# At most three 1 MB weight loads under way, from block 24 on, in a decoder step bound by its weight stream

**Trace summary.** How to read it: one execution, slowest core, us unless ns; L and a number is a source line. 1 busy time by engine, 2 the same in 40 slices (tenths; PEclk the granted TensorE clock), 3 DMA queues, 4 the chain that set the end, 5 groups by cost and what they waited for, 6 DMA issues and landing times.

```text
span 444.6 us, 7195 instructions; the slowest of 8 cores (441.1 to 444.6 us)
## 1 busy us (share of the span) xinstructions
PE 370.8 (83%) x2321; PEld 271.9 (61%) x2321; DVE 296.7 (67%) x413; ACT 243.0 (55%) x300; POOL 34.8 (8%) x90
## 2 busy tenths in 40 slices
PE   1474999997865999989899986957956999999992
PEld 0132669855534777868676454744735878878781
DVE  0426569865517788887886545756748789889764
ACT  1104472763405688776873335515326897888842
POOL 8630006400000000000000000000000000000000
PEclk9985899998966999999999668969886999999997
DMA  7999999999999999999999999999999999999971
GB/s 196 322 334 330 343 340 334 342 318 324 349 339 331 345 338 343 340 331 342 335 334 346 344 337 345 332 341 334 332 342 344 341 338 340 338 335 342 337 248 48
DMA packets 20845, 144.18 MB, mean 324 GB/s; under 512 B 2381, under 2 KB 2637, under 8 KB 3785
## 3 DMA queue, kind: packets, MB, share of 16 engines
q1 hardware_dynamic: 20442, 142.82, 95.5%
q0 software_dynamic: 224, 0.66, 0.4%
q10 hardware_dynamic: 144, 0.26, 0.2%
HBM read 142.54 MB, written 1.18 MB: 323 GB/s over the span
## 4 chain that ended last, share of the span: by engine, by line
PE 43%; DMA 38%; DVE 9%; issue 4%; ACT 4%; SPq 1%; DVEq 0%; ACTq 0%
DMA raw<-in_stream 38%; PE psum L606 28%; DVE w_lo L1028 4%; PE psum L529 4%; PE psum L697 3%; PE psum L504 2%; ACT w_hi L809 2%; PE psum L516 2%; PE psum L621 1%; SPq L381 1%; PE psum L779 1%; DVE h L1115 1%; DVE h L1110 1%; DVE ft_lo L1122 1%; DVE h_lo L1122 0%
## 5 line engine op out<-in xcount | busy, mean ns | idle before, releaser
L1028 DVE TENSOR_TENSOR w_lo<-raw,w_hi 128x1024 fp32r<-128x1024 f32 x172 | 202.9, 1221 | 59.1 <-ACT w_hi L809 54.1
L809 ACT ACTIVATE w_hi<-raw 128x1024 fp32r<-128x1024 f32 x172 | 175.3, 1054 | 96.2 <-DMA raw<-in_stream 65.7
L606 PE MATMUL psum<-w_hi,h_hi 128*128 128x512 f32 x248 | 104.6, 422 | 29.6 <-DVE w_lo L1028 29.5
L606 PE MATMUL psum<-w_lo,h_hi 128*128 128x512 f32 x248 | 101.9, 411 | 0.0
L606 PE MATMUL psum<-w_hi,h_lo 128*128 128x512 f32 x248 | 101.2, 408 | 0.0
L606 PEld LDWEIGHTS psum<-w_hi,h_hi 128*128 128x128 f32 x248 | 49.6, 200 | 49.2 <-issue 38.9
L529 PE MATMUL psum<-raw,cT 128*32 128x256 f32 x720 | 54.2, 446 | 26.4 <-DMA raw<-in_stream 26.3
L606 PEld LDWEIGHTS psum<-w_hi,h_lo 128*128 128x128 f32 x248 | 49.6, 200 | 11.2
L529 PEld LDWEIGHTS psum<-raw,cT 128*32 128x32 f32 x720 | 23.9, 122 | 52.9 <-issue 44.2
L606 PEld LDWEIGHTS psum<-w_lo,h_hi 128*128 128x128 f32 x248 | 49.8, 201 | 9.8
L606 PE MATMUL psum<-w_hi,ft_hi 128*128 128x512 f32 x96 | 38.7, 403 | 3.9 <-DVE w_lo L1028 3.9
(11 more groups left out here) (137 smaller groups left out, 273.8 us busy)
## 6 DMA issues: line engine op xcount, KB each, us to landing
raw<-in_stream SPq DMA_DIRECT2D x133, 1024.0 KB, 28.5
raw<-in_stream SPq DMA_DIRECT2D x2, 512.0 KB, 27.6
x<-in_x SPq DMA_DIRECT2D x1, 512.0 KB, 9.4
ws_t<-in_ws_t SPq DMA_DIRECT2D x1, 512.0 KB, 25.9
w_pool<-in_w_pool SPq DMA_DIRECT2D x1, 256.0 KB, 23.7
out_y<-xn SPq DMA_DIRECT2D x1, 256.0 KB, 2.4
out_y<-xn ACTq DMA_DIRECT2D x1, 256.0 KB, 2.7
slot<-in_slot SPq DMA_DIRECT2D x1, 197.0 KB, 33.5
```

The costliest lines, as they stand in the source:

```text
L606: mm = nc.tensor.matmul(out[:, b, :], act[a][:, k0 + kk, :], w[c][:, piece * BANK:(piece + 1) * BANK], start=(first and kk == 0 and i == 0 ...
L809: sc.activation(w_hi[:, (2 * s + half) % HALVES, :], raw[:, n % RING, half * D:(half + 1) * D], ACT.Copy)\
L1028: dv.tensor_tensor(w_lo[:, buf, :], raw[:, n % RING, half * D:(half + 1) * D], w_hi[:, buf, :].bitcast(F32), ALU.subtract).then_inc(lo_rea ...
```

**Old kernel.**

| what | value |
|---|---|
| median of the timed runs | 447.98 us (2 runs) |
| the profiled execution's own time | 446.18 us |
| its span, slowest core (core 1) | 444.6 us |
| spans of the cores | 441.1 to 444.6 us |
| TensorE / DVE / ACT busy | 83% / 67% / 55% of the span |
| moved by DMA on that core | 144.18 MB, mean 324 GB/s |
| the weight stream | 133 loads of 1 MB and 2 of half, median 28.5 us from issue to landing |

**Reference program.**

```python
for l in range(DEPTH):                        # DEPTH = 2
    sh1, sc1, gt1, sh2, sc2, gt2 = adaln(c, w_ada[l], b_ada[l])   # silu(c) @ (1024 x 6144)
    h = rmsnorm(x, g_mix[l]) * (1 + sc1) + sh1
    if l % 2 == 0:   # [conv module | causal pooling], h @ (1024 x 1536) ... @ (1024 x 1024)
        out, ch, ph = even_mixer(h, ...)
    else:            # gated by a causal spatial product, h @ (1024 x 2048) ... @ (1024 x 1024)
        out, vrows = odd_mixer(h, ...)
    x = x + gt1 * out
    h = rmsnorm(x, g_ffn[l]) * (1 + sc2) + sh2
    f = jnp.square(jax.nn.relu(h @ w_ffn1[l])) @ w_ffn2[l]        # 1024 -> 4096 -> 1024
    x = x + gt2 * f
return rmsnorm(x, g_final), ...
```

**Modification.** From block 24 on, `slot_free` first waits until block n - 3 has landed, and then, as before, for the slot. So when block n goes out, at most n-2, n-1 and n are under way. Blocks 0 to 23 and all other loads are issued as before.

```diff
 RING = 11
 AHEAD = 3
+
+THIN_FROM, UNDER_WAY = 24, 3
 HALVES = 4
...
                 before = n - RING
                 if before < 0:
                     return
+                if n >= THIN_FROM:
+
+                    raw_landed(sp, n - UNDER_WAY)
                 if ORDER[before] in SPLIT_OF and ORDER[before][0] not in ("in_ab", "in_pool"):
                     parts_ready(sp, SPLIT_OF[ORDER[before]], 1)
                 else:
                     sp.wait_ge(block_used, before + 1)
```

**Estimate beforehand.** Stream arrival bounds the kernel, competing with matmuls. Refill, issue and throughput cost 0; landings come 1.5 us earlier: 446.2 - 1.5 = 444.7 us, or 446.5 us on the timed runs' scale; range 443.0 to 457 us.

**After the run.** Change in run time: -0.44%.

The changed kernel takes 445.0 us (median of 28 runs), the kernel before, timed beside it 27 times, 446.68 us. The ratio is 0.9956, with a 95% interval of 0.9944 to 0.9967: 1.7 to 2.0 us faster, clear of noise and within 2%. The profiled execution of the changed kernel took 445.16 us, its span 443.6 us on core 2.

What follows compares the result with a forecast made beforehand.

Steps and rivals of the forecast that it cites:

- Direction and size: Whole run: a gain of 0.5 to 3 us, computed as 1.5 us, from earlier stream landings; chance 0.45.
- residual spread: Stream from block 24: fastest engines pause until the 16 engines lie about 3.5 us apart instead of 5.
- The level: Whole run: 444.7 us from the profiled execution, 446.5 us on the scale of two timed runs with median 447.98.
- Issue, slots and what queues behind SP: SP's queue: 0.33 us per issue, later slot waits and y's store cost nothing, under cover of at least 17 us.
- Refill: Each new wait: from landing to the next block's first bytes 2.7 us, hidden under 6.2 us of queued work.
- about 3 us each: SP's queue in the next profile: 110 waits for the stream's own landings, each of about this length.
- The lag: End of the stream: landings up to 2.9 us later than the bytes moved would allow; about half, 1.5 us, gained.
- what one engine leaves the others take: Full stream: paused engines cost no throughput, as the remaining ones get 10 to 20% faster; cost 0.
- 3% of idle engines: Small-loss rival, full stream: 1.5 us pauses by turns, a third stays lost, 3.4 us more, 451.4 us; chance 0.14.
- the second rival: From SP's wait to first bytes takes over 6.2 us, all engines stand still; 457 or 466 us; chance 0.16.
- Core 1's last stream wait: Core 1's chain of waits in the next profile: ends before 327 us, against 327.05 us before.
- The first rival: Whole stream: slow engines are slow by themselves, fast ones just pause; no gain, 448.0 us; chance 0.22.

Runs made afterwards that it cites:

- the drained queue: Kernel before the change, but SP issues block 66 only when block 65 has landed, so the queue runs empty once; 451.14 us (one run).

**Why the prediction was right, and where its steps missed.**

**Direction and size.** Forecast was a gain of 1.5 us from landings that come earlier; measured 1.7 us between the medians, and 1.5 us on the average core. 445.0 us lies in the range of 443.0 to 457.0. That the two sizes agree so closely is luck: 1.5 us was the middle between nothing and 2.9, not a result. The prediction's own residual spread, 3.5 of 5 us, would have left 2.0 of the 2.9 us of lag and a gain of 0.9.

**The level.** The 446.5 us took the median of two runs, 447.98, as its scale; 27 runs put it at 446.68. The 1.8 us that was added for it was scatter: 444.7 us, the sum against the profiled execution's own time, was closer to the 445.0 measured.

**Issue, slots and what queues behind SP cost nothing:** held. All 110 new waits held SP up, y's store still waited 15.6 us for its data, and the issues of 1 to 3 us that came all through the run before are gone from 80 us on. In 5 places SP still waited for a slot too, 18.0 us in total, all of it before 100 us.

**Refill.** 2.7 us was taken from the earlier trace rows; one block under way showed 2.0 to 2.6, the drained queue 2.0. Choosing SP's own rows over POOL's stores was right. The longest waits of SP, 15.1 us, belong to the first waits, while the deep queue of blocks 0 to 23 runs off; "about 3 us each" holds for the mean of 309.6 / 110 = 2.8.

**The lag.** Taken as 2.9 us from the earlier trace rows, 3.0 by all cores. Its fall, put at half, was 1.2 us in the one profile and 1.6 in the other. Part of that fall is fast engines that end later, so it is not the gain; block 132 shows the gain directly, 1.4 us. The spread was to settle at about 3.5 us; the 16 parts of a block land over 2.4 to 2.8 us from block 24 on. Block 98, the last modulation block ahead of the second feed-forward part, is used at 325.9 us before and at 325.4 and 325.0 us in the two profiles with three, means of the cores; the sign fits, single executions give no more.

**The step that failed** is the one on throughput: "what one engine leaves the others take". It was read from the tail and stated in general. With three under way it held (337 and 339 GB/s at a share of 1.00, and no 3% of idle engines either, which the computed 1.5 us pause in each period would have made; with a refill of 2.0 us it is shorter, and with the waits on a quarter of the blocks the lag stayed at 1.9 us, so few pauses are needed). Where the queue was cut late, from block 120, it failed: 325 GB/s at 0.97. With two it failed: 7.4% where 2% was the most expected. And with it the condition of the second rival: the point was put at a refill above what is left under way, 6.2 us for three. For two that would be 3.09 us, which the refill stays under, and the loss is there all the same. For two, refill plus what the engines are apart is 2.0 + 1.4 = 3.4 us, over the 3.09. For three the same sum is 2.0 + 2.5 = 4.5 us, under 6.2, and yet the engines come no further apart: three has less room than the prediction's sum gives it, and why is open.

**A sign that did not come.** Core 1's last stream wait was to end before 327 us. In the new execution it ends at 431.86 us; three pieces of its chain:

```profile
404.85 9.58 DMA raw<-in_stream
414.55 9.63 DMA raw<-in_stream
424.31 7.55 DMA raw<-in_stream
```

Whether a core's chain leaves the stream at 327 us or at 432 us changes from core to core and execution to execution, as cores 0 and 4 had shown in the earlier trace rows. The chain also reads differently now: 89% of core 2's is DMA, since each landing is now what releases the next issue, and the pieces are 8 to 10 us long instead of 24 to 30. That share says nothing about a heavier load.

**The first rival,** no gain because slow engines are slow by themselves, is refuted by the average core's 1.5 us and by block 132's last part, 1.4 us earlier. So the Trainium skill's remark ("DMA: Bandwidth & Descriptors", "SWDGE vs HWDGE vs iDMA") that a bulk load runs at the pace of its slowest engine, made there of loads beside other traffic that slowed some of their engines, does not bar this gain: the runs agree that the slowest sets the landing, but here the slowest ends earlier when the quick engines are held. Which engines are slow, and why, no view of these traces shows, and it stays open; so do the reasons for which two under way moves fewer bytes per busy engine.

**What to carry to other kernels.**

In a stream-bound kernel the depth of the load queue is no sign of safety or of waste: four or six loads instead of nine or ten did nothing, only the edge matters. Measure the refill (one load under way, 2.0 to 2.6 us here) and the spread of the engines (4 to 6 us). Their sum, 6 to 8.6 us, is what the window plays against: four loads leave 9.3 us of work under way and changed nothing, three leave 6.2 us and gained 0.44%, two leave 3.1 us and cost 7.4%. So without these numbers the deeper queue is the better bet. Cut the queue early, while the engines still lie close together. And judge such a change by the average core over many runs, since single profiles scatter more than it gives.

**What the runs showed of the hardware.**

A core that streams beside the others at 339 GB/s moved 434 GB/s in a window of 1 us just after its queue had been drained and filled again. From the last bytes of one load to the first of the next, with the semaphore and SP's issue between, it took 1.25 to 3.0 us, mean 2.0. Sixteen engines with equal work drifted to a lag of 2.2 us by 220 us and 3.0 us by 433 us, and to 3.3 and 3.8 us with four and six loads under way (on another chip); a window of three held it at 1.4 to 1.8 us, and 24 blocks (74 us) without it did not bring it back. Bringing the engines together late, from block 120 on, cost about 1 us of the stream.
